# Eight-core encoder block: the keys' stage reordered in its first tile, its weights, its own tokens' pieces and its tables

## Chip, cores and metric

The kernel runs on the 8 cores of one Trainium2 chip, each on an eighth of the query tokens. The metric is the device time of the slowest core in microseconds (us). TensorE (PE) does the matmuls, VectorE (DVE) and ScalarE (ACT) the element-wise work, GpSimd (POOL) some more of it, and SyncE (SP) issues most transfers. POOL issues those that change float32 to bf16 on the way.

## Reference

```python
def reference(x, positions, ...):                 # x: 2 x 8192 x 1024, float32
    z = rms_norm(x, norm1_g) @ w_in
    u, v, c_q, c_kv, k_rope, gate_logits = split(z)        # 1024, 1024, 384, 256, 64, 2048
    y_a = gmlp_branch(u, v, ...)                  # mixes positions within chunks of 128
    y_b = mla_branch(c_q, c_kv, k_rope, positions, ...)
    gates = sigmoid(gate_logits).reshape(B, S, 2, D)
    x = x + (gates[:, :, 0] * y_a + gates[:, :, 1] * y_b) @ w_out
    return x + conv_gated_mlp(x, ...)

def mla_branch(c_q, c_kv, k_rope, positions, ...):
    q  = rms_norm((rms_norm(c_q) @ w_uq), per head)         # 8 heads of 128 + 64
    kv = rms_norm(c_kv) @ w_ukv                             # 8 heads of 128 keys + 128 values
    k  = rms_norm(concat(k_nope, k_rope shared by the heads))
    q, k = rotate the last 64 of each by cos/sin(positions * inv_freq)
    return softmax(q k / sqrt(192)) v @ w_b_o               # dense, both directions
```

## The kernel before

Each core owns 2048 query tokens (and 2 halo tokens) of one batch entry, and works out keys and values for all 8192 tokens of that entry by itself. The program has these stages, each engine with a queue of its own written out by hand: keys (about the first 380 us of the trace), queries (to about 480 us), the two halo tokens, attention (the longest), the gMLP branch, the gated merge and the feed-forward part. The change lies in the keys' stage and its seams alone.

**Keys' stage.** The 8192 tokens come as 16 tiles of 512 (`NT = 16`). Tiles 3, 6, 9 and 12 (`OWNT`) are the core's own tokens, which also need the query projection. Tile `t` goes through: `load_x` (POOL, 1 MB written as bf16 into one of four buffers), `x_squares` (POOL four, DVE two, ACT two of the 8 slices), `ones_x` (PE, sum over channels), `rstd_x` (ACT: logarithm and two exponentials into `rx[t % 2]`), `proj_r` and `proj_c` (PE, with `wK`), `k_rope_in` (DVE, rotary part times `rx`), `sqr` (POOL), `sums_kr`, `sum_c` (PE), `rstd_c` (ACT), `kv_norm` (DVE). In the following loop turn four steps `j` make keys and values: `make_k` and `make_v` (PE, weights `wkv`) write bank pairs 4/5 and 6/7 in turn, `k_squares` (ACT) squares the keys, `k_copy` (DVE) and `v_copy` (DVE or ACT) copy to three staging buffers `kst`, `vst_k`, and SP stores these to `kT_keep`, `v_keep`. `k_copy(n)` needs the store of `n - 3` landed. PE's `make_k(n + 1)` needs the bank pair that `k_copy(n)` frees; `proj_q(t, 0)` needs the one of `k_copy(n + 1)`.

In this text T(t) is the time at which PE runs `sums_kr(t)`; in loop turn t that is PE's halfway point.

**Tables.** `tables(0)` and `tables(1)` turn positions into angles on DVE and into sines on ACT (`cosines` on DVE finishes them). SP then cuts them up for each tile (`table_tile`, four transfers of 64 KB), and at the end of the stage copies the own tokens' parts into `tabq` (`TQ_PARTS`, 24 transfers), which the queries' stage waits for (`d_tq`).

**Own tokens' pieces.** The normalised input of the own tokens is worked out again from its float32 form and kept in device memory for later stages. For each own tile there are four pieces `m = 4 i ... 4 i + 3`: SP's `own_load(m)` brings 512 KB of float32 into one of two buffers `xf`, `x_norm(m)` multiplies by gain and `rx` (pieces 0 and 1 on DVE, 2 and 3 on POOL), and SP's `keep(m)` stores it. `own_load(m)` waits for `x_norm(m - 2)`. `rstd_x(t)` two tiles after an own tile writes the buffer `rx` that the last piece reads, and waits for it: `e.wait_ge(a_xn, xnc(4 * OWNT.index(t - 2) + 3))`.

**Weights.** `wK` (1.5 MB) and later `wQ` (1.5 MB) pass through one float32 buffer `wst` and are scaled by the norm's gain on DVE and ACT (`scale_w`); `wkv` is loaded by POOL.

Of the kernel before, what the change touches and what calls it, by code (L numbers as in the profile page):

```python
# [90 lines left out]
def k3(ap, k):  # L91
    return ap.rearrange("p (k n) -> p k n", k=k)


def build():
# [400 lines left out]
    def sp_prog(e):  # L496
# [37 lines left out]
        def store_v(n):  # L534
# [4 lines left out]
                    for r0, src in ((0, cosP), (32, cosP), (64, sinP), (96, sinP)) for i, p in enumerate(OWNT)]  # L539
        TQ_PARTS += [(tabq[r0:r0 + 32, 2048 + i:2049 + i], src[32 * i:32 * i + 32, 2048:2049])  # L540
                     for r0, src in ((0, cosP), (32, cosP), (64, sinP), (96, sinP)) for i in range(2)]

        e.dma_start(out=wst, in_=k3(wK_d, 8)).then_inc(d_wst, 16)
        tab_part(0, 1024)
        tab_part(1024, NP4)
        e.wait_ge(w_sc, 2)
        e.dma_start(out=wst, in_=k3(wQ_d, 8)).then_inc(d_wst, 16)
        e.wait_ge(t_cos, 1)
        e.wait_ge(t_act, 3)
        table_tile(0)  # L550
# [4 lines left out]
        for t in range(1, NT + 1):  # L555
            for j in range(4):
                store_k(4 * t - 4 + j)
                store_v(4 * t - 4 + j)
                if t in OWNT and j < 2:
                    m = 4 * OWNT.index(t) + j  # L560
                    keep(m)
                    own_load(m + 2)
                if t - 1 in OWNT and j < 2:
                    keep(4 * OWNT.index(t - 1) + 2 + j)
                if t + 1 in OWNT and j < 2:
                    own_load(4 * OWNT.index(t + 1) + j)
                if j == 1 and t + 2 < NT:
                    table_tile(t + 2)
                if t >= 15:
                    if t == 15 and j == 0:  # L570
                        e.wait_ge(a_prj, 15)
                    for x in range(3):
                        out, src = TQ_PARTS[12 * (t - 15) + 3 * j + x]
                        e.dma_start(out=out, in_=src).then_inc(d_tq, 16)
                if t % 4 == 0 and j == 0:
                    e.wait_ge(a_rt, t)
                    cs = slice((t - 4) * 512, t * 512)
                    e.dma_start(out=RT[64:128, cs], in_=RT[0:64, cs]).then_inc(d_rt, 16)
            if t == 13:
                own_load(16)  # L580
                own_load(17)
            if t == 14:
                keep(16)
                keep(17)
# [52 lines left out]
    def pe_prog(e):  # L637
# [55 lines left out]

        def make_v(n):
            kk = slice(n * 128, (n + 1) * 128)
            b = turn("v", n)
            for half in range(2):
                inst = chain(e, PB[b + half], [(kvnT[:, c, kk], wkv[:, c, 1024 + half * 512:1536 + half * 512]) for c in range(2)])
            inst.then_inc(a_v, 1)
# [326 lines left out]
        sums(BL, 1, 7)  # L1026
        u_halo()
        v_chunk(2)
        e.wait_ge(d_cst, 16)
        e.wait_ge(p_ln, 2 * H)  # L1030
        for half in range(2):
            inst = e.matmul(PB[6 + half], lhsT=ones, rhs=wsT[:, half * 512:(half + 1) * 512], start=True, stop=True)
# [137 lines left out]
    def act_prog(e):  # L1170
# [95 lines left out]
        def scale_w(w, ks, n):  # L1266
# [3 lines left out]
                inst = act(w[:, k, :], wst[:, k, :], AF.Identity, scale=col("n1g", k))  # L1270
            inst.then_inc(w_sc, 1)

        scale_w(wK, range(4, 8), 16)
        tables(0)
        x_squares(0)
        tables(1)
        rstd_x(0)
        x_squares(1)
        c_squares(0)
        rstd_c(0)  # L1280
        for t in range(1, NT):
            n = 4 * t - 4
            rstd_x(t)
            k_squares(n)
            v_copy(n)
            if t < NT - 1:
                x_squares(x_next(t)[0])
            k_squares(n + 1)
            c_squares(t)
            if t in OWNT:  # L1290
                q_squares(2 * OWNT.index(t))
            k_squares(n + 2)
            v_copy(n + 2)
            rstd_c(t)
            if t in OWNT:
                q_squares(2 * OWNT.index(t) + 1)
                q_eps(OWNT.index(t))
            if t == 13:
                rstd_x(HALO)
                x_squares(14)  # L1300
            k_squares(n + 3)
            if t == 13:
                q_squares(8)
                q_eps(4)
            if t == 1:
                scale_w(wQ, range(8), 32)
        for j in range(4):
            k_squares(4 * NT - 4 + j)
            if j % 2 == 0:
# [150 lines left out]
    def dve_prog(e):  # L1460
# [24 lines left out]
        tt(qgs, col("qgBC"), col("sgn"), ALU.mult)  # L1485
        tt(kgs, col("kgBC"), col("sgn"), ALU.mult).then_inc(v_const, 1)

        def tables(i):
            tc = TABS[i]
            if i == 1:  # L1490
                e.wait_ge(d_pos2, 64)
            ts(t_ang[:, tc], t_pk[:, tc], col("invf"), None, ALU.mult).then_inc(t_dve, 1)
            e.wait_ge(t_dve, 5 * i + 1)
            ts(t_pk[:, tc], t_ang[:, tc], 1.0 / TWO_PI, None, ALU.mult).then_inc(t_dve, 1)
            e.wait_ge(t_dve, 5 * i + 2)
            stt(t_r1[:, tc], t_pk[:, tc], -C1, t_ang[:, tc], ALU.mult, ALU.add).then_inc(t_dve, 1)
            e.wait_ge(t_dve, 5 * i + 3)
            stt(t_ang[:, tc], t_pk[:, tc], -C2, t_r1[:, tc], ALU.mult, ALU.add).then_inc(t_dve, 1)
            e.wait_ge(t_dve, 5 * i + 4)
            ts(t_r1[:, tc], t_ang[:, tc], PI_SAFE, -PI_SAFE, ALU.min, ALU.max).then_inc(t_dve, 1)  # L1500

        def cosines(i):
            tc = TABS[i]
            e.wait_ge(t_act, 3 * (i + 1))
            ts(cosP[:, tc], t_ang[:, tc], -2.0, 1.0, ALU.mult, ALU.add).then_inc(t_cos, 1)

        e.wait_ge(d_wst, 16)
        inst = None
        for k in range(4):
# [82 lines left out]
                inst = stt(k3(xn[m % 2], 2)[:, k, :], k3(xf[m % 2], 2)[:, k, :], col("n1g", m % 4 * 2 + k), rx[OWNT[m // 4] % 2])  # L1592
            inst.then_inc(a_xn, 1)

        e.wait_ge(d_pos, 64)
        tables(0)
        tables(1)
        x_squares(0)
        cosines(0)
        k_rope_in(0)  # L1600
        cosines(1)
        kr_sums(0)
        x_squares(1)
        kv_norm(0)
        rope_k(0)
        for t in range(1, NT):
            n = 4 * t - 4
            k_rope_in(t)
            k_copy(n)
            if t in OWNT:  # L1610
                x_norm(4 * OWNT.index(t))
            rope_k(t)
            k_copy(n + 1)
            if t in OWNT:
                x_norm(4 * OWNT.index(t) + 1)
            v_copy(n + 1)
            if t in OWNT:
                q_keep(2 * OWNT.index(t))
            kr_sums(t)
            if t < NT - 1:  # L1620
                x_squares(x_next(t)[0])
            k_copy(n + 2)
            kv_norm(t)
            if t in OWNT:
                q_keep(2 * OWNT.index(t) + 1)
            k_copy(n + 3)
            v_copy(n + 3)
            if t == 13:
                x_squares(14)
                q_keep(8)  # L1630
# [282 lines left out]
    def pool_prog(e):  # L1913
# [33 lines left out]
        def x_norm(m):  # L1947
# [10 lines left out]
            e.wait_ge(a_xn, xnc(m) - 1)  # L1958
            tt(o3, x3, rxs(t)[:, 0:n].unsqueeze(1).to_broadcast([128, ks, n]), ALU.mult).then_inc(a_xn, 1)

        load_x(0)
        e.wait_ge(d_xb[0], 16)
        load_x(1)
        x_squares(0)
        wload(wkv, wkv_d, 2, d_wkv)
        load_x(2)
        for t in range(NT):
            e.wait_ge(a_t, t + 1)
# [19 lines left out]
                x_norm(17)  # L1988
            if t in OWNT:
                x_norm(4 * OWNT.index(t) + 2)  # L1990
                x_norm(4 * OWNT.index(t) + 3)
        e.dma_start(out=ident, in_=ident_d).then_inc(d_halo, 16)
        phase_end(e, PH_KEYS)
        e.dma_start(out=wukT, in_=wukT_d, max_dma_last_dim=8192).then_inc(d_halo, 16)
        for pr in range(17):
# [7 lines left out]
            else:  # L2003
                tt(uq[o][0:64, 0:16], uq[o][0:64, 0:16], vq[o][0:64, 0:16], ALU.add).then_inc(q_add, 1)
            e.wait_ge(q_add, pr + 1)
            for i in two:
                j, h = QITEM[i]
                hf = (slice(0, 64), slice(64, 128))[j % 2]
# [209 lines left out]
```

## Time and profile before

| | |
|---|---|
| runs shown (three) | 2770.68, 2704.93, 2580.17 us; median 2704.93 |
| the profiled execution | 2583.92 us |
| its span, slowest core (core 6) | 2582.4 us (the others 2565.8 to 2580.1) |
| outside the span | 1.5 us |
| busy in the span: PE, DVE, ACT, POOL | 95%, 74%, 64%, 21% |
| keys' stage, first to last sums of rotary keys | T(0) 44.2 us, T(15) 361.3 us |

The span is cut in the profile in 40 slices of 64.6 us; the first six hold the keys' stage. An engine's digit there is its busy share in tenths. A line of the timeline gives start, duration, engine, line of the program, operation, what it writes and reads, and in brackets how long the engine had been idle before it and what ended that. SPq is SP's queue: its lines are the times in which it issues a transfer, not the transfer's own.

### The profile page before, as it was taken

Reading aid. Unit: us, or ns where it says so; the run is one execution under the profiler, and the core shown is the slowest. Engines: PE = TensorE matmul, PEld = TensorE weight load, DVE = VectorE, ACT = ScalarE, POOL = GpSimd, SP = SyncE. Lnnn points to the kernel's source line nnn. Section 1 sums busy time; section 2 is a strip of 40 time slices with the busy share of each in tenths; the row PEclk is TensorE's granted clock in tenths of the full one; section 3 lists DMA queues with packets and bytes.
Section 4 is the critical chain, followed back from the end, with each engine's and each line's share of the span. In section 5 each row is a group of like instructions: output and inputs, shape, how many; then the busy total and the mean of one; then the engine's idle time right before and its main releaser. Section 6 shows DMA issues by size and latency. Waiting matters only on the chain.

```text
span 2582.4 us, 56260 instructions; the slowest of 8 cores (2565.8 to 2582.4 us)
## 1 busy us (share of the span) xinstructions
PE 2442.9 (95%) x17783; PEld 1139.4 (44%) x17899; DVE 1911.5 (74%) x2179; ACT 1651.5 (64%) x1746; POOL 547.9 (21%) x462
## 2 busy tenths in 40 slices
PE   4889877799999999999999999999999999999999
PEld 1334432454444444444444444444555544444444
DVE  4667657599999999999999999955221277735981
ACT  3555547599999999999999999933111134412440
POOL 3455546400000000000000000013433224422440
PEclk8999999899999999999999999999999999999999
DMA  8988870442111120302112030040454226864754
GB/s 172 202 208 221 211 201 12 100 99 75 26 51 50 27 75 2 96 5 70 31 46 55 22 80 9 16 81 1 86 66 49 62 51 74 108 104 79 90 73 112
DMA packets 236871, 206.44 MB, mean 80 GB/s; under 512 B 110128, under 2 KB 191408, under 8 KB 236336
## 3 DMA queue, kind: packets, MB, share of 16 engines
q0 software_dynamic: 92368, 70.04, 20.3%
q1 hardware_dynamic: 144224, 132.80, 18.3%
q8 instruction: 160, 2.62, 0.4%
q14 instruction: 119, 0.97, 0.1%
HBM read 217.77 MB, written 46.66 MB: 102 GB/s over the span
## 4 chain that ended last, share of the span: by engine, by line
PE 80%; DVE 5%; DMA 5%; issue 3%; POOL 2%; ACT 2%; SPq 2%; DVEq 0%; POOLq 0%; ACTq 0%; another core or an unknown queue 0%
PE psum L335 29%; PE psum L899 9%; PE psum L901 8%; PE psum L920 8%; PE psum L903 8%; PE psum L929 8%; PE psum L1162 6%; DVE big L1463 3%; ACT big L1172 2%; DMA kT_keep<-big 2%; POOL big L1915 2%; PE psum L938 1%; PE psum L941 1%; DMA big<-xkv 1%; DMA big<-xn_keep 1%
## 5 line engine op out<-in xcount | busy, mean ns | idle before, releaser
L1172 ACT ACTIVATE big<-psum,big 128x1024 bf16<-128x1024 f32 (+3 forms) x1134 | 1201.2, 1113 | 264.7 <-PE psum L335 233.0
L335 PE MATMUL psum<-big 128*128 128x512 bf16 (+4 forms) x5688 | 1083.3, 346 | 113.5 <-DVE big L1550 30.0
L1472 DVE TENSOR_TENSOR big<-big 128x1024 f32<-128x1024 bf16 (+4 forms) x994 | 1118.8, 1202 | 30.1 <-ACT big L1172 24.6
L335 PEld LDWEIGHTS psum<-big 128*128 128x128 bf16 x5775 | 508.4, 98 | 674.6 <-issue 193.6
L1172 ACT ACTIVATE big<-psum 128x1024 bf16<-128x1024 f32 (+6 forms) x379 | 287.7, 787 | 470.9 <-PE psum L335 422.4
L1463 DVE SCALAR_TENSOR_TENSOR big<-psum,big 128x1023 f32<-128x1023 f32 (+5 forms) x435 | 356.3, 843 | 62.7 <-ACT big L1172 30.4
L899 PE MATMUL psum<-big 64*128 64x512 bf16 x1024 | 385.9, 377 | 1.0 <-DMA big<-kT_keep 0.7
L900 PE MATMUL psum<-big 64*128 64x512 bf16 x1024 | 386.2, 377 | 0.0
L902 PE MATMUL psum<-big 64*128 64x512 bf16 x1024 | 386.0, 377 | 0.0
L901 PE MATMUL psum<-big 64*128 64x512 bf16 x1024 | 386.0, 377 | 0.0
L904 PE MATMUL psum<-big 64*128 64x512 bf16 x1024 | 385.8, 377 | 0.0
L903 PE MATMUL psum<-big 64*128 64x512 bf16 x1024 | 385.8, 377 | 0.0
L1915 POOL TENSOR_TENSOR big<-big 128x512 bf16<-128x512 bf16 (+8 forms) x237 | 290.2, 1240 | 393.8 <-DVE big L1472 246.8
L1472 DVE TENSOR_TENSOR big<-psum,big 128x410 f32<-128x410 f32 (+4 forms) x206 | 101.3, 531 | 357.9 <-ACT big L1172 198.8
L929 PE MATMUL psum<-big 64*128 64x512 bf16 x1024 | 303.0, 376 | 0.7 <-PE psum L921 0.7
L920 PE MATMUL psum<-big 64*128 64x512 bf16 x1024 | 303.2, 376 | 0.5 <-PE psum L930 0.5
L921 PE MATMUL psum<-big 64*128 64x512 bf16 x1024 | 303.2, 376 | 0.0
L930 PE MATMUL psum<-big 64*128 64x512 bf16 x1024 | 303.0, 376 | 0.0
L2017 POOL DMA_DIRECT2D big<-wsT x1 | 0.7, 712 | 1100.0 <-PE psum L941 1100.0
L1172 ACT ACTIVATE big<-big 128x512 f32<-128x512 f32 (+7 forms) x202 | 157.8, 795 | 85.0 <-DVE big L1472 37.6
L899 PEld LDWEIGHTS psum<-big 64*128 64x128 bf16 x1024 | 96.4, 94 | 128.8 <-issue 15.6
L920 PEld LDWEIGHTS psum<-big 64*128 64x128 bf16 x1024 | 95.1, 94 | 124.6 <-issue 7.8
(92 smaller groups left out, 1812.4 us busy)
## 6 DMA issues: line engine op xcount, KB each, us to landing
big<-wup POOLq DMA_DIRECT2D x44, 512.0 KB, 6.1
big<-xkv POOLq DMA_DIRECT2D x16, 1024.0 KB, 14.1
kT_keep<-big SPq DMA_DIRECT2D x64, 256.0 KB, 6.6
v_keep<-big SPq DMA_DIRECT2D x64, 256.0 KB, 6.8
big<-kT_keep SPq DMA_DIRECT2D x64, 256.0 KB, 2.9
big<-kT_keep SPq DMA_DIRECT2D x128, 128.0 KB, 3.5
big<-v_keep SPq DMA_DIRECT2D x64, 256.0 KB, 3.9
big<-wdn POOLq DMA_DIRECT2D x16, 704.0 KB, 8.8
```

Source lines behind the costliest of these rows:

```text
L335: inst = e.matmul(out, lhsT=l, rhs=rh, start=(i == 0), stop=(i == len(pairs) - 1))
L899: e.matmul(sa, lhsT=RT[LO, ks], rhs=QR[LO, h, qx], start=True, stop=False, skip_group_check=True)
L900: e.matmul(sb, lhsT=RT[HI, ks], rhs=QR[HI, h, qx], start=True, stop=False, skip_group_check=True)
L901: e.matmul(sa, lhsT=KT[LO, ks], rhs=QN[LO, h, qa], start=False, stop=False, skip_group_check=True)
L902: e.matmul(sb, lhsT=KT[HI, ks], rhs=QN[HI, h, qc], start=False, stop=False, skip_group_check=True)
L903: e.matmul(sa, lhsT=KX[LO, ks], rhs=QX[LO, h, qx], start=False, stop=True, skip_group_check=True).then_inc(p_sa, 1)
L904: e.matmul(sb, lhsT=KX[HI, ks], rhs=QX[HI, h, qx], start=False, stop=True, skip_group_check=True).then_inc(p_s, 1)
L920: e.matmul(PB[4], lhsT=VV[LO, ks], rhs=prob(n)[LO, 0:512], start=first, stop=False, skip_group_check=True).then_inc(p_v1a, 1)
L929: e.matmul(PB[5], lhsT=VV[LO, ks], rhs=prob(n)[LO, 512:1024], start=False, stop=end, skip_group_check=True).then_inc(p_v2a, 1)
L1172: return e.activation(out=out, in_=in_, func=func, **kw)
L1463: return e.scalar_tensor_tensor(out=out, in0=in0, scalar=scalar, in1=in1, op0=op0, op1=op1)
L1472: return e.tensor_tensor(out=out, in0=in0, in1=in1, op=op)
```

## The change

- **Start.** SP fetches the first 1024 positions first, then the key weights, then the other positions. POOL loads the first tile only when those first positions have landed (`d_pos`). `wkv` comes in two parts, the keys' columns ahead of POOL's first squares, the values' columns behind them, on `d_cst`. DVE works out angles 0 ahead of scaling `wK`, and angles 1 behind `k_rope_in(0)`, in two parts (`tables_a`, `tables_b`); ACT works out sines 0 ahead of scaling `wK` and sines 1 behind `rstd_c(0)`.
- **Query weights.** Their load goes from before the tables to loop turn 1, behind the first keys' and values' stores; ACT scales them in loop turn 2 ahead of `rstd_c(2)`, where it did so at the end of loop turn 1.
- **Own pieces.** DVE's `x_norm` of pieces 0 and 1 moves behind `v_copy(n + 1)` and behind the second `q_keep`. POOL's piece 3 moves to the next loop turn. `keep` and `own_load` follow: steps j = 1, 2 where it was 0, 1; `keep` of piece 2 in turn t + 1, of piece 3 in turn t + 2. The first two `own_load` of all go from steps 0, 1 to steps 2, 3 of turn 2.
- **Own tables.** All 24 transfers are issued in loop turn 15, six a step, where it was three a step in turns 15 and 16.
- **Queries' stage.** POOL waits for the last stores before it writes the second rotated queries, as they lie on `kst` and `vst_k`.

```diff
@@ sp_prog
+        tab_part(0, 1024)
         e.dma_start(out=wst, in_=k3(wK_d, 8)).then_inc(d_wst, 16)
-        tab_part(0, 1024)
         tab_part(1024, NP4)
-        e.wait_ge(w_sc, 2)
-        e.dma_start(out=wst, in_=k3(wQ_d, 8)).then_inc(d_wst, 16)
...
-                if t in OWNT and j < 2:
-                    m = 4 * OWNT.index(t) + j
+                if t in OWNT and j in (1, 2):
+                    m = 4 * OWNT.index(t) + j - 1
                     keep(m)
                     own_load(m + 2)
-                if t - 1 in OWNT and j < 2:
-                    keep(4 * OWNT.index(t - 1) + 2 + j)
-                if t + 1 in OWNT and j < 2:
+                if t - 1 in OWNT and j == 1:
+                    keep(4 * OWNT.index(t - 1) + 2)
+                if t - 2 in OWNT and j == 0:
+                    keep(4 * OWNT.index(t - 2) + 3)
+                if t + 1 == OWNT[0] and j >= 2:
+                    own_load(j - 2)
+                elif t + 1 in OWNT[1:] and j < 2:
                     own_load(4 * OWNT.index(t + 1) + j)
+                if t == 1 and j == 0:
+                    e.wait_ge(w_sc, 2)
+                    e.dma_start(out=wst, in_=k3(wQ_d, 8)).then_inc(d_wst, 16)
...
-                if t >= 15:
-                    if t == 15 and j == 0:
+                if t == 15:
+                    if j == 0:
                         e.wait_ge(a_prj, 15)
-                    for x in range(3):
-                        out, src = TQ_PARTS[12 * (t - 15) + 3 * j + x]
+                    for x in range(6):
+                        out, src = TQ_PARTS[6 * j + x]
@@ act_prog
+        tables(0)
         scale_w(wK, range(4, 8), 16)
-        tables(0)
         x_squares(0)
+        rstd_x(0)
+        c_squares(0)
+        x_squares(1)
+        rstd_c(0)
         tables(1)
-        rstd_x(0)
-        x_squares(1)
-        c_squares(0)
-        rstd_c(0)
...
             v_copy(n + 2)
+            if t == 2:
+                scale_w(wQ, range(8), 32)
             rstd_c(t)
...
-            if t == 1:
-                scale_w(wQ, range(8), 32)
@@ dve_prog
+        tables_a(0)
+        tables_b(0)
         e.wait_ge(d_wst, 16)
...
-        e.wait_ge(d_pos, 64)
-        tables(0)
-        tables(1)
         x_squares(0)
         cosines(0)
         k_rope_in(0)
-        cosines(1)
+        tables_a(1)
         kr_sums(0)
         x_squares(1)
+        tables_b(1)
         kv_norm(0)
         rope_k(0)
+        cosines(1)
...
             k_copy(n)
+            rope_k(t)
+            k_copy(n + 1)
+            v_copy(n + 1)
             if t in OWNT:
                 x_norm(4 * OWNT.index(t))
-            rope_k(t)
-            k_copy(n + 1)
-            if t in OWNT:
-                x_norm(4 * OWNT.index(t) + 1)
-            v_copy(n + 1)
-            if t in OWNT:
                 q_keep(2 * OWNT.index(t))
...
                 q_keep(2 * OWNT.index(t) + 1)
+                x_norm(4 * OWNT.index(t) + 1)
@@ pool_prog
+        e.wait_ge(d_pos, 64)
         load_x(0)
         e.wait_ge(d_xb[0], 16)
         load_x(1)
+        wload(wkv[:, :, 0:1024], wkv_d[:, 0:1024], 2, d_wkv)
         x_squares(0)
-        wload(wkv, wkv_d, 2, d_wkv)
+        wload(wkv[:, :, 1024:2048], wkv_d[:, 1024:2048], 2, d_cst)
         load_x(2)
...
                 x_norm(4 * OWNT.index(t) + 2)
-                x_norm(4 * OWNT.index(t) + 3)
+            if t - 1 in OWNT:
+                x_norm(4 * OWNT.index(t - 1) + 3)
...
+            if pr == 1:
+                for i in range(3):
+                    e.wait_ge(d_kst[i], KST_AT[i])
+                    e.wait_ge(d_vst[i], KST_AT[i])
```

## Rows read from the trace of the kernel before

**Rows 1.** The page: PE's busy tenths in 40 slices of the span.
```profile
PE   4889877799999999999999999999999999999999
```
**Rows 2.** Busy time by stretch: each engine's busy us and count, then clock, DMA share, GB/s.
```profile
160.00:180.00 20.00, 14.59 (x85) 6.09 (x86) 12.24 (x15) 6.93 (x9) 6.92 (x7) 0.83 1.03 239
180.00:200.00 20.00, 19.25 (x120) 8.82 (x121) 13.69 (x16) 12.58 (x16) 18.43 (x13) 1.00 0.53 171
```
**Rows 3.** Timeline of POOL, DVE, PE and ACT over the first 56 us.
```profile
1.57 0.84 POOL L1935 DMA_DIRECT2D big<-xkv  x1 [0.89 <-POOLq L96]
...
19.81 1.55 DVE L1468 TENSOR_SCALAR big<-big 128x1024 f32<-128x1024 int32 x2 [5.09 <-DMA big<-posp]
...
20.32 5.03 PE L335 MATMUL psum<-big 128*128 128x512 bf16 x16 [20.32 <-DMA big<-xkv]
...
21.53 4.03 POOL L1915 TENSOR_TENSOR big<-big 128x512 bf16<-128x512 bf16 x4
...
33.81 3.16 ACT L1172 ACTIVATE big<-big 128x1025 f32<-128x1025 f32 x3 [0.84 <-DVE big L1469]
...
34.46 6.47 PE L335 MATMUL psum<-big 128*128 128x512 bf16 x16 [9.11 <-DVE big L1472]
...
38.11 1.28 ACT L1172 ACT_TABLE_LOAD   x1 [1.14 <-PE psum L335]
...
39.41 0.69 ACT L1172 ACTIVATE big<-psum,big 128x512 f32<-128x512 f32 x1
...
52.50 0.69 ACT L1172 ACTIVATE big<-psum,big 128x512 f32<-128x512 f32 x1 [4.60 <-PE psum L335]
```
**Rows 4.** Timeline of PE: the sums of tiles 2, 3, 5 and 6.
```profile
82.72 0.24 PE L712 MATMUL psum<-big 128*128 128x1 bf16 x4
...
108.99 0.24 PE L712 MATMUL psum<-big 128*128 128x1 bf16 x4
...
147.58 0.24 PE L712 MATMUL psum<-big 128*128 128x1 bf16 x4
...
173.92 0.24 PE L712 MATMUL psum<-big 128*128 128x1 bf16 x4
```
**Rows 5.** The chain that ended last, 0 to 420 us: start, us, what.
```profile
68.88 4.73 ACT big L1172 x9
...
152.50 13.68 DMA kT_keep<-big
```
**Rows 6.** Timeline of DVE and PE ahead of own tile 6.
```profile
159.91 5.20 DVE L1463 SCALAR_TENSOR_TENSOR big<-big 128x512 bf16<-128x512 f32 x4
...
166.27 1.22 DVE L1550 CAST big<-psum 128x1024 bf16<-128x1024 f32 x1 [1.17 <-DMA kT_keep<-big]
...
167.64 6.44 PE L335 MATMUL psum<-big 128*128 128x512 bf16 x16 [3.89 <-DVE big L1550]
```
**Rows 7.** Timeline of SP, POOL and ACT around own tile 6.
```profile
162.75 0.45 SPq L516 DMA_DIRECT2D big<-xkv  x1
...
179.62 3.11 POOL L1956 TENSOR_SCALAR big<-big 128x512 f32<-128x512 f32 x2 [13.06 <-DMA big<-xkv]
...
188.72 8.24 POOL L1915 TENSOR_TENSOR big<-big 128x1024 bf16<-128x1024 f32 x6
...
201.59 0.68 ACT L1172 ACTIVATE big<-psum,big 128x512 f32<-128x512 f32 x1
```
**Rows 8.** DMA issues, 60 to 361 us: count, KB each, median us to landing.
```profile
big<-xkv SPq DMA_DIRECT2D x16, 512.0 KB, 12.0
```
**Rows 9.** Timeline of SP and DVE at the stage's end.
```profile
360.54 0.46 SPq L532 DMA_DIRECT2D kT_keep<-big  x1
...
384.63 2.80 SPq L574 DMA_DIRECT2D big<-big  x3
...
379.28 1.23 DVE L1550 CAST big<-psum 128x1024 bf16<-128x1024 f32 x1 [0.60 <-ACT big L1172]
...
391.44 4.62 DVE L1463 SCALAR_TENSOR_TENSOR big<-psum,big 64x16 f32<-64x16 f32 x8 [8.93 <-DMA big<-big]
```

More of the change, by code:

```diff
@@ L695, in make_v @@
             kk = slice(n * 128, (n + 1) * 128)
+            if n == 0:
+                e.wait_ge(d_cst, 32)
             b = turn("v", n)
@@ L1028, in pe_prog @@
         v_chunk(2)
-        e.wait_ge(d_cst, 16)
+        e.wait_ge(d_cst, 48)
         e.wait_ge(p_ln, 2 * H)
@@ L1486, in dve_prog, with tables_a @@
         tt(kgs, col("kgBC"), col("sgn"), ALU.mult).then_inc(v_const, 1)
-        def tables(i):
+        def tables_a(i):
             tc = TABS[i]
-            if i == 1:
-                e.wait_ge(d_pos2, 64)
+            e.wait_ge(d_pos2 if i else d_pos, 64)
             ts(t_ang[:, tc], t_pk[:, tc], col("invf"), None, ALU.mult).then_inc(t_dve, 1)
@@ L1494, in tables, with tables_b @@
             ts(t_pk[:, tc], t_ang[:, tc], 1.0 / TWO_PI, None, ALU.mult).then_inc(t_dve, 1)
+        def tables_b(i):
+            tc = TABS[i]
             e.wait_ge(t_dve, 5 * i + 2)
```

## The prediction

> **What bounds the kernel now.** I read the page first: PE is at 9 tenths from the ninth slice on, and below that in the first eight, which hold the keys' and the queries' stage [rows 1]. Only there can a reordering give time back, and what it gives arrives at the end nearly whole, since PE is busy behind it. Next the stretches by 20 us: around own tile 6 PE is busy 14.6 of 20 us while the transfers' share is 1.03, and in the next 20 us PE is at 19.3 while that share is 0.53 [rows 2]. So the stage is held neither by PE nor by transfers throughout; they take turns. Then the start, engine by engine [rows 3], the sums of each tile as a clock [rows 4], the chain that ended last [rows 5], and what ended each wait [rows 6, 7]. Four places lose time:
> - The start. The first tile lands at 20.3 us, PE's first 16 matmuls are done at 25.4, and then PE idles 9.1 us until 34.46, because `x_squares(0)` stands on DVE behind both sets of angles [rows 3].
> - The scaling of the query weights on ACT, which the chain shows as a piece of 4.73 us [rows 5].
> - The own tiles. T(5) to T(6) is 173.92 - 147.58 = 26.3 us, T(2) to T(3) 108.99 - 82.72 = 26.3 us [rows 4]. Ahead of T(6) DVE's `k_copy(21)` starts at 166.27 and PE waits 3.89 us for it, then runs its 16 matmuls in 6.44 us [rows 6], at a granted clock that falls to 0.83 over the 20 us. In the next stretch, at clock 1.00, 120 instructions take 19.25 us [rows 2]; 36 of them are the small ones of the sums (1.2 us), so a matmul of 512 columns takes 0.215 us, and 16 take 3.5.
> - The end. DVE waits 8.93 us for the last tables [rows 9].
>
> I make the sum against the profiled execution: span 2582.4 us, 2583.92 with what lies around it. That is near the fastest of the three runs shown (2580.17) and 121 us under their median 2704.93, whose other two runs are 4.7% and 7.2% above it; the forecast is for an execution like the profiled one.
>
> **Start.** (a) First positions ahead of the key weights: SP issued eight position transfers in 4.93 us, 0.62 each, so four go out between 1.5 and 4.0, and I take them landed at 6.4, since the other small load, `cols`, took 2.6 us. DVE's angles 0 take 5.0 us without POOL beside them (two, two and one instruction of 0.77, 1.24 and 0.7 us) and then end near 11.4, under cover of the tile's load. (b) The first tile's load waits for those positions, so it goes out at 6.4 instead of 1.57 [rows 3]. That costs between 0 (the tile and the same 2.5 MB of SP's share the engines, and the total stays; it ended at 20.3) and 4.8 us (the whole delay). I take 0.5, nearer to the first, because the tile needed 18.7 us from issue to landing [rows 3] where the tile loads of this stage need 14.1 in the median: it spent that time sharing with the work that now goes ahead of it. (c) `x_squares(0)` on DVE then comes right behind the tile's landing. What is late next is POOL: it issues `load_x(1)` and two `wkv` parts (0.78 and 1.17 us) and then squares for 4.03 us [rows 3], done at 20.8 + 2.0 + 4.0 = 26.8. `ones_x(0)` moves from 34.46 to about 27.3, 7 us earlier, and with less idle time before it PE may run it somewhat faster. (d) Sines 1 now stand between `rstd_c(0)` and `rstd_x(1)`. The path is: `k_rope_in(0)` near 34, POOL's `sqr`, the sums, `rstd_c(0)` near 39.5; on DVE angles 1 end near 42.5; then ACT: table load 1.28, sines 3.16, table load 1.28 again [rows 3], so `rstd_x(1)` starts near 48.3 instead of 52.50: 4.2 us earlier. `k_squares(0)`, which before still waited 1.2 us for PE behind that, follows directly and gains up to 5.6. I take -5 for the start, from -8 (all of (c)) to 0.
>
> A row beside a page: the table load takes 1.28 us and the next activation starts 1.30 us after it started [rows 3]. The Trainium skill (ScalarE: Activation LUTs, What ACT_TABLE_LOAD costs) gives about 2.66 us for a switch, a drain with it. By the page the two switches that (d) adds would cost 5.3 us where the row says 2.6, and the start would gain 2.7 us less. The trace doesn't show that drain here, so the row stands.
>
> **Query weights.** The 4.3 us on ACT (eight of about 0.53) leave the end of turn 1, where PE waited 3.4 us behind them, and enter turn 2 ahead of `rstd_c(2)`. I walk that turn: `rstd_c` normally starts some 3.6 us after T(t) and `k_squares(n + 3)` at T(t) + 6.25; both come later, `k_copy(n + 3)` ends 3.4 us later than its usual T(t) + 8.7, and PE needs the bank pair it frees. So turn 1 gains 4 and turn 2 loses 3.3. The load itself, 1.5 MB, now lies in SP's queue ahead of the store of keys 1, which `k_copy(4)` needs some 12 us later; it took 10.8 us before. Cover is thin: 0 to 3 us, I take 0.5.
>
> **Own tile 3.** `own_load(0)` and `(1)` leave SP's queue from in front of the store that `k_copy(9)` waits for, and `x_norm(0)` (about 2.8 of the 5.20 us of four such instructions [rows 6]) leaves DVE's way to it. Both holds go at once. The 26.3 us become 16.3 + 3.5 + the 3.3 of the line above, 23.1: 3.2 gained. `x_norm(0)` fits where DVE idled 5.4 us for ACT. POOL's shorter turn 3 gives about 1 us behind it (PE had waited 0.95 and 1.19 us for POOL in turns 3 and 4).
>
> **Own tiles 6, 9, 12.** Here the move of `x_norm` alone doesn't help: with it in front, DVE was ready at 165.1 and still waited 1.17 us for the store of keys 18 [rows 6], issued at 152.50 and landed 13.68 us later [rows 5]. In front of that store in SP's queue stand two own loads of 512 KB, two stores and the four tables of the next tile, and `own_load(4)` and `(5)` stay at steps 0 and 1. Without `x_norm` DVE waits 4 us instead of 1.2, to the same moment. `keep` of piece 3 now comes into that queue too: 256 KB, 0.5 us. So +0.5 each, +1.5 in all, between -15 and +3.
> The Trainium skill (DMA: Bandwidth & Descriptors, Queues, rings and completion order) says that on each DMA engine descriptors of one queue are consumed in ring order and queues take turns packet by packet. By that rule a store is held by all that SP issued before it, whoever waits less on DVE. The 13.68 us for 256 KB agree [rows 5].
>
> **Piece 3 on POOL.** This adds an order: `own_load(2)` of a tile goes out behind `x_norm(0)`, at about T + 0.7 where it was T - 11.2 (162.75 against 173.92) [rows 4, 7]. POOL's piece 2 waits for it, and behind POOL's wait stand `sqr`, `x_squares` and `load_x` of the next turn. An own load takes 12.0 us in the median [rows 8], 6.7 to 16.9 in single cases. I take 10, since the share was low behind T(6) [rows 2]. Piece 2 takes 3.11 + 0.1 + 2.35 = 5.6 us and ends at T + 16.3; before, POOL was free at T + 17.2 (its `sqr` is in the row at 188.72, behind 2.35 us) [rows 7], and PE did not wait. Then 5.9 us of `sqr` and squares, 0.8, 1.3, and piece 3 runs from T + 24.4 to T + 30. ACT wants to write the buffer at 201.59, T + 27.7 [rows 7]. So `rstd_x(t + 2)` is held 2 us, from 0 to 4, and PE passes it on, as its banks hang on it. In turns 8 and 11, and less in 5: +5 in all. In turn 14 there is room.
>
> **End.** SP issues without a gap from 360.54 to 387.4: 16 stores, 24 table pieces and one more [rows 9], 0.65 us each. The same 41 go out after the change; only their order differs. With six pieces a step SP is through with tile 15 at 360.5 + 19 to 21.5 = 380 to 382, and only then issues the store of keys 60, 6.5 to 8.5 us later than before. It lands 2.9 us later, and `k_copy(63)`, at 379.28 before [rows 9], has to wait for it until 383 to 385. The stage's barrier moves from 382.7 to 386 to 388.4. The tables have landed by then, so the 8.93 us are gone, but the first rotation starts at 388 to 390.3 instead of 391.44, and ACT and PE haven't worked ahead for it, which they had by some 3 us. Net -1, between -9 (SP isn't the bound after all) and +3. POOL's new waits for the last stores (landed by 390) end before its second sum can start: 0.
>
> **Sum.** -5 - 4 + 0.5 (weights in turn 1) - 3.2 - 1 + 1.5 + 5 - 1 = -7.2. 2583.9 - 7.2 = 2576.7, say 2577; with the smaller doubts 2568 to 2585.
>
> **Rivals.**
> - A: the own tiles 6, 9 and 12 lose their stall. If the stores land some 3 us earlier because the `keep`s and later own loads spread out, PE's 3.9 us and the 2.9 us of slow clock go, three times, less what is left of the wait: -16 against my +1.5. 2577 - 17 = 2560. For it: T(5) to T(6) is 6.5 us above 16.3 + 3.5. Against it: what stands ahead of that store doesn't change.
> - B: the end gives its whole wait, as SP gets ahead in tile 15. 2577 - 8 = 2569. Against it the unbroken issuing.
> - C, slower than before: own loads issued at T + 0.7 take 16.9 us. Then piece 2 ends at T + 23.3, POOL's `sqr` is 4 to 5 us too late for PE in each turn behind an own tile, and piece 3 holds `rstd_x` 3.7 us more in three. 4 x 5 + 3 x 3.7 = 31 in place of my 5: 2603. It decides from a landing time of about 11 us, and the median of before is 12.0 [rows 8]; against it, those loads then went out into a full queue, and now into an emptier one.
> - D: the start gives nothing, as the first tile lands 4.8 us later: 2582.
>
> **Chances.** Forecast 0.5, A 0.13, B 0.1, C 0.17, D 0.1. The forecast's own range is 2568 to 2585. The range to hold 8 in 10 takes in B, D, most of A and the lower half of C: 2560 to 2599. About 2% (52 us) is what a measurement of this kernel tells from no change; no case reaches it. For what I haven't thought of: faster 0.03, within 0.94, slower 0.03.
>
> **What would show it.** In the profile after: `ones_x(0)` near 27 us; three loads of tables ahead of `rstd_x(1)`, that at 48; T(2) some 9 us earlier and T(3) 12; a wait of DVE for a keys' store ahead of T(6), T(9), T(12) of about 4 us, PE's wait as before; POOL's wait for an own load ending near T + 10; ACT's `rstd_x` of tiles 8 and 11 behind POOL; no wait of DVE for tables at the end, but one of `k_copy(63)` for a store. The forecast is wrong if that store isn't late, if PE doesn't wait ahead of T(6), or if POOL's pieces come later than said.

## The result, and the profile after

The changed kernel takes 2573.2 us in the median of 10 runs (2571.04 to 2684.87), the kernel before 2581.76 (10 runs, 2578.59 to 2804.19). The ratio is 0.9976, 95% interval 0.9967 to 0.9986: 6 us gained, between 3.6 and 8.5. In some executions one die runs at a lower clock and is slower, so ratios are of the undisturbed executions alone (the medians above are of all ten), and where it happened in a profile (piece 3 with 2 on POOL, piece 3 on DVE) the turns given are those of the other die. The forecast was 7.2 us. The total is right; two of its terms were wrong by 6 to 8 us and cancelled, which the turns show.

The page of the changed kernel, slowest core; PE's busy tenths stand beside [rows 1].

```profile
span 2570.3 us, 56388 instructions; the slowest of 8 cores (2554.9 to 2570.3 us)
...
PE   4898877799999999999999999999999999999999
```

The eighth slice is still at 7 and the ninth at 9: a gain of some microseconds is too small to show in slices of 64 us, and behind the eighth the tenths are the same. The start, on the timelines of POOL, DVE, PE and ACT (start, us, engine; in brackets the idle time and what ended it), answers to [rows 3]:

```profile
6.67 1.18 POOL L1943 DMA_DIRECT2D big<-xkv  x1 [5.98 <-DMA big<-posp]
...
6.14 1.55 DVE L1475 TENSOR_SCALAR big<-big 128x1024 f32<-128x1024 int32 x2 [2.16 <-DMA big<-posp]
...
21.60 5.44 PE L335 MATMUL psum<-big 128*128 128x512 bf16 x16 [21.60 <-DMA big<-xkv]
28.53 3.61 PE L335 MATMUL psum<-big 128*128 128x512 bf16 x16 [1.48 <-POOL big L1923]
...
43.84 1.28 ACT L1179 ACT_TABLE_LOAD   x1 [3.50 <-DVE big L1476]
45.14 3.16 ACT L1179 ACTIVATE big<-big 128x1025 f32<-128x1025 f32 x3
48.31 1.28 ACT L1179 ACT_TABLE_LOAD   x1
49.61 0.69 ACT L1179 ACTIVATE big<-psum,big 128x512 f32<-128x512 f32 x1
```

The first tile goes out 5.1 us later and lands 1.3 us later. PE's second group starts at 28.53 instead of 34.46 and takes 3.61 us at a granted clock of 1.00, where it took 6.47 us at 0.55 behind 9.1 us of idleness. The way to `rstd_x(1)`, the last line, then passes both table loads, as forecast.

Turn 1, on the timeline of DVE, then the chain that ended last (start, us, what), then PE:

```profile
74.26 1.23 DVE L1561 CAST big<-psum 128x1024 bf16<-128x1024 f32 x1 [5.55 <-DMA kT_keep<-big]
```
```profile
58.20 15.96 DMA kT_keep<-big
```
```profile
75.63 5.74 PE L335 MATMUL psum<-big 128*128 128x512 bf16 x16 [4.62 <-DVE big L1561]
```

The query weights were issued at 55.33 and landed after 12.6 us. The store of keys 1, 256 KB, issued 2.9 us behind them and awaited by `k_copy(4)`, landed after 16 us. The 1.5 MB stood in front of it.

Own tile 6, timeline of DVE, POOL and ACT, answers to [rows 6, 7]. The last two lines are the same thing for tile 3, two turns behind it:

```profile
160.75 1.23 DVE L1561 CAST big<-psum 128x1024 bf16<-128x1024 f32 x1 [0.29 <-DMA kT_keep<-big]
161.89 1.21 DVE L1568 CAST big<-psum 128x1024 bf16<-128x1024 f32 x1
163.14 2.45 DVE L1470 SCALAR_TENSOR_TENSOR big<-big 128x512 bf16<-128x512 f32 x2
...
177.18 3.11 POOL L1964 TENSOR_SCALAR big<-big 128x512 f32<-128x512 f32 x2 [12.81 <-DMA big<-xkv]
...
133.65 2.35 POOL L1923 TENSOR_TENSOR big<-big 128x1024 bf16<-128x1024 f32 x1
...
136.09 0.69 ACT L1179 ACTIVATE big<-psum,big 128x512 f32<-128x512 f32 x1 [3.31 <-POOL big L1923]
```

On this core DVE waits 0.3 us for the store, not 4, and PE has no stall ahead of T(6) = 165.57. POOL's wait for piece 2 ends at T + 11.6. Piece 3 of tile 3 holds ACT's `rstd_x(5)` by 3.31 us.

The end, timeline of SP and DVE, answers to [rows 9]:

```profile
371.95 0.51 SPq L532 DMA_DIRECT2D kT_keep<-big  x1
...
373.65 0.53 SPq L532 DMA_DIRECT2D kT_keep<-big  x1
...
376.08 1.22 DVE L1561 CAST big<-psum 128x1024 bf16<-128x1024 f32 x1 [5.28 <-DMA kT_keep<-big]
...
381.43 0.48 DVE L1470 SCALAR_TENSOR_TENSOR big<-psum,big 64x16 f32<-64x16 f32 x2 [2.12 <-ACT big L1179]
```

The wait for tables is gone. In its place `k_copy(63)` waits 5.28 us for the store of keys 60, which SP issued at 371.95 and which landed after 4.0 us (the one at 373.65 is of keys 61).

### The profile page after: what moved, and what is told of

Read it like the earlier page. It is cut to its first block, busy times and chain, and to the rows that moved or that the text cites. A ratio compares the mean times of both kernels' runs of the same rounds, so it can differ in the third digit from the quotient of the medians.

```text
span 2570.3 us, 56388 instructions; the slowest of 8 cores (2554.9 to 2570.3 us)
## 1 busy us (share of the span) xinstructions
PE 2441.0 (95%) x17899; PEld 1140.8 (44%) x17899; DVE 1910.8 (74%) x2179; ACT 1653.4 (64%) x1748; POOL 549.5 (21%) x464
## 3 DMA queue, kind: packets, MB, share of 16 engines
q0 software_dynamic: 92656, 70.04, 20.4%
## 4 chain that ended last, share of the span: by engine, by line
PE 79%; DMA 5%; DVE 5%; POOL 4%; issue 3%; ACT 2%; SPq 1%; POOLq 0%; DVEq 0%; ACTq 0%
PE psum L335 27%; PE psum L906 9%; PE psum L908 8%; PE psum L910 8%; PE psum L927 8%; PE psum L936 8%; PE psum L1169 6%; DVE big L1470 3%; POOL big L1923 2%; ACT big L1179 2%; DMA big<-xkv 2%; PE psum L945 1%; DMA v_keep<-big 1%; DMA kT_keep<-big 1%; PE psum L948 1%
## 5 line engine op out<-in xcount | busy, mean ns | idle before, releaser
L906 PEld LDWEIGHTS psum<-big 64*128 64x128 bf16 x1024 | 96.4, 94 | 128.6 <-issue 16.7
## 6 DMA issues: line engine op xcount, KB each, us to landing
big<-xkv POOLq DMA_DIRECT2D x16, 1024.0 KB, 12.7
```

The source lines that it names most:

```text
L906: e.matmul(sa, lhsT=RT[LO, ks], rhs=QR[LO, h, qx], start=True, stop=False, skip_group_check=True)
```

## The experiments

Below, T(t) is the median of the cores in one profile of each kernel, and the length of a turn is T(t + 1) - T(t). "Held" turns are those two behind an own tile (4 to 5, 7 to 8, 10 to 11) that take over 19 us. Own turns are those that end in T(6), T(9), T(12); their column is the mean of the cores and of the three. The last column is T(15) to the first matmul of the halo stage, so the end and the queries' stage.

```
kernel                      ratio [95%]            T(1)  T(2)   T(3)   T(15)  own turn  held  behind T(15)
before                      1                      62.0  82.1  106.4  354.6    23.4    0/24   115.3
changed                     0.9976 [.9967,.9986]   57.2  80.1  103.2  344.4    21.0    4/24   114.7
own pieces alone            0.9973 [.9962,.9984]   61.0  81.8  102.3  350.2    20.8   18/24   114.5
end alone                   1.0004 [.9987,1.0021]  60.9  81.7  105.9  352.1    23.5    0/24   113.2
changed, DVE piece back     1.0000 [.9991,1.001]   57.3  80.2  107.5  356.2    23.6    2/24   112.9
changed, piece 3 with 2     1.0042 [1.0026,1.0059] 57.4  79.9  103.1  360.0    21.5    0/12   114.1
changed, weights early      0.9962 [.9949,.9975]   57.5  74.2   97.3  344.5    21.0   15/24   114.4
changed, piece 3 on DVE     0.9961 [.9945,.9976]   56.8  78.6  101.7  344.8    22.5    0/12   113.3
changed, tables half POOL   0.9959 [.9944,.9973]   57.5  80.5  103.6  350.7    21.4   10/24   108.8
the last three changes      0.9932 [.9918,.9946]   57.2  73.9   97.0  340.7    22.4    0/24   109.6
```

The kernels "changed" and "tables half POOL" issue the same up to turn 15, and their T(15) differ by 6.3 us, T(3) to T(12) by 178.7 against 182.3 us in the mean of the cores. So a single profile places the middle of the stage to some 4 us only; what follows rests on waits, on counts over cores, and on the ratios.

**Own pieces alone.** The kernel before with this edit:

```diff
             k_copy(n)
-            if t in OWNT:
-                x_norm(4 * OWNT.index(t))
             rope_k(t)
             k_copy(n + 1)
-            if t in OWNT:
-                x_norm(4 * OWNT.index(t) + 1)
             v_copy(n + 1)
             if t in OWNT:
+                x_norm(4 * OWNT.index(t))
...
                 q_keep(2 * OWNT.index(t) + 1)
+                x_norm(4 * OWNT.index(t) + 1)
...
-                x_norm(4 * OWNT.index(t) + 3)
+            if t - 1 in OWNT:
+                x_norm(4 * OWNT.index(t - 1) + 3)
```

and SP's `keep` and `own_load` as in the changed kernel, but for the first two loads.

> The kernel before with the own pieces' part alone (x_norm on DVE and POOL, keep and own_load moved; the first two own loads of all stay in steps 0 and 1). Theory: this part is what shortens the turns of own tiles 6, 9 and 12 by 2 to 3.5 us each and lengthens the turn two behind by about 1, so T(13) comes 5 to 9 us earlier than before, and the ratio is 0.9965 to 0.998. Rival (that of the record): those turns stay, as the store of the keys is late whatever DVE does, and the turn two behind costs 1 to 3 us each: T(13) within 2 us or later, ratio 0.999 to 1.001.

Measured: ratio 0.9973, a gain as large as that of the whole change. Own turns take 20.8 us for 23.4, so the rival, which is the record's, falls in its main point: these turns do not stay. But the turn two behind takes 19.8 for 16.8, three times the 1 us of the theory and at the upper end of the rival's price, and T(13) comes 4.2 us earlier, short of the 5 to 9 expected. In this profile the three own turns give 7.9 us and the three turns two behind take 9.0; what stays is the turn to T(3), 20.5 us for 24.3. T(3) is 102.3 us, earlier than in the changed kernel (103.2): there the start's gain is spent on the weights' load and on the scaling in turn 2.

**DVE's piece back.**

```diff
             k_copy(n)
+            if t in OWNT:
+                x_norm(4 * OWNT.index(t))
             rope_k(t)
             k_copy(n + 1)
             v_copy(n + 1)
             if t in OWNT:
-                x_norm(4 * OWNT.index(t))
```

> The changed kernel with DVE's piece 0 back ahead of rope_k; all else of the own pieces stays moved. Theory: what shortened own turns 6, 9 and 12 is its place on DVE: the store of the keys lands only shortly after DVE is ready without the piece (0.3 us in the slowest core's turn 6), so with the piece in front the copy is late by 2 to 3 us, PE stalls and its clock falls: the four own turns get 2 to 5 us longer each (23 to 25 us where it is 20.4 to 23.2), and the ratio to the kernel before is 1.000 to 1.004. Rival: it is the later own loads and keeps that let the keys' store land sooner (about 10 us after issue instead of 13.7); with those kept, DVE's place counts under 1.5 us a turn and the ratio is 0.997 to 0.999.

Measured: 1.0000, so the gain of the changed kernel is gone. Turn 2 to 3 takes 27.3 us for 23.2, the other own turns 23.3, 23.0 and 24.4 for 20.6, 21.2 and 20.4. Its timeline ahead of T(3), DVE and PE:

```profile
96.80 5.20 DVE L1470 SCALAR_TENSOR_TENSOR big<-big 128x512 bf16<-128x512 f32 x4
101.93 1.21 DVE L1561 CAST big<-psum 128x1024 bf16<-128x1024 f32 x1
...
103.39 5.30 PE L335 MATMUL psum<-big 128*128 128x512 bf16 x16 [2.75 <-DVE big L1561]
```

DVE goes from the four instructions to the copy without waiting for any store, and PE stalls 2.75 us and then needs 5.30 for what takes 3.61 without a stall. Two instructions on DVE cost the own turn 2 to 4 us. The same reading over all cores shows what the record had wrong. The figures are means over the 24 copies ahead of T(6), T(9), T(12), in us; "free" is when DVE is done with what stands in front of the copy, counted like "landed" and "copy" from the issue of the store that the copy needs:

```
kernel                      free   landed  copy   copies that wait for the store
before                      12.5   12.2    12.7    7 of 24
end alone                   12.5   11.8    12.7    6 of 24
changed, DVE piece back     12.8   11.8    12.9    2 of 24
changed                     10.0   10.8    11.0   18 of 24
changed, tables half POOL   10.1   11.4    11.5   20 of 24
```

Before, the store was mostly in time, but only by 0.5 to 1.0 us, and DVE came last. With the piece gone DVE is free 2.4 to 2.8 us earlier and waits for the store in most cases (0.9 us in the mean in the changed kernel), and the store itself lands 0.4 to 1.4 us sooner than in the rows with the piece in front. Why it does, no run separates. The copy is 1.2 to 1.9 us sooner, and from the copy to the sums takes 5.0 us instead of 5.6 to 5.8, at a mean granted clock of 0.97 instead of 0.81 to 0.85.

**Piece 3 back with piece 2 on POOL.**

```diff
                 x_norm(4 * OWNT.index(t) + 2)
-            if t - 1 in OWNT:
-                x_norm(4 * OWNT.index(t - 1) + 3)
+                x_norm(4 * OWNT.index(t) + 3)
```

> The changed kernel with piece 3 on POOL back in the own tile's turn, right behind piece 2. Theory: the last piece in the next turn is what holds rstd_x two tiles behind (ACT waited 3.3 us for POOL in turn 5 of the slowest core); put back, that wait goes, but POOL's sqr of the next turn waits for two pieces whose loads now come late: own_load(3) lands near T + 22, so the turn behind an own tile gets 4 to 9 us longer, four times, and the kernel 10 to 25 us slower than the changed one (ratio to before 1.001 to 1.007). Rival: the loads land soon enough, the turn behind loses under 2 us, and the gain of the turns 6, 9, 12 is lost or kept without regard to it: ratio 0.996 to 0.999.

Measured: 1.0042, 17 us slower than the changed kernel. No turn is held, but each turn right behind an own tile takes 23.4 to 23.8 us for 20.2 to 20.6. Its timeline, POOL and PE (core 1):

```profile
115.71 3.12 POOL L1964 TENSOR_SCALAR big<-big 128x512 f32<-128x512 f32 x2 [13.31 <-DMA big<-xkv]
118.97 2.36 POOL L1923 TENSOR_TENSOR big<-big 128x1024 bf16<-128x1024 f32 x1
121.56 3.28 POOL L1964 TENSOR_SCALAR big<-big 128x512 f32<-128x512 f32 x2 [0.23 <-POOL big L1923]
...
128.59 0.24 PE L719 MATMUL psum<-big 128*128 128x1 bf16 x4 [4.46 <-POOL big L1923]
```

With T(3) = 103.81 the load of piece 2 lands at T + 11.9; two pieces behind it keep `sqr` back and PE waits 4.46 us for it. Later loads without a later piece 3 are a loss: this is the price of rival C, met by this order and avoided by the change's.

**Query weights early.**

```diff
+        e.wait_ge(w_sc, 2)
+        e.dma_start(out=wst, in_=k3(wQ_d, 8)).then_inc(d_wst, 16)
         e.wait_ge(t_cos, 1)
...
-                if t == 1 and j == 0:
-                    e.wait_ge(w_sc, 2)
-                    e.dma_start(out=wst, in_=k3(wQ_d, 8)).then_inc(d_wst, 16)
```

> The changed kernel with the load of the query weights back ahead of the tables; its scaling stays in turn 2. Theory: in the changed kernel the 1.5 MB stand in SP's queue ahead of the store of keys 2, so that k_copy(5) waited 5.6 us for it (landing 16 us) and PE 4.6 us at a slower clock afterwards; without them T(2) comes 5 to 7 us earlier than in the changed kernel (T(1) to T(2) 16 to 18 us where it is 22.8 in the median of the cores), T(3) 4 to 7 us earlier, and about 4 to 6 us of it reach the end: 8 to 13 us under the kernel before (ratio 0.995 to 0.997). Rival: the engines are full in that stretch whatever the order (DMA share 0.9 and more), so the load only moves its contention into the start, the first and second tile land later, T(1) comes 4 us later and the end stays where the changed kernel has it (ratio 0.9976).

Measured: the first half of the theory holds, turn 1 to 2 takes 16.7 us for 22.8, T(1) doesn't move, and T(3) is 5.9 us earlier. (What the expectation calls keys 2 and `k_copy(5)` are keys 1 and `k_copy(4)`.) Of the end, 0.9962 against 0.9976 with overlapping intervals says that between nothing and all of it arrives. In this profile T(15) is where the changed kernel has it: 15 of 24 turns were held, against 4 and 10 in the two profiles of the same order. A held turn and the own turn behind it take 41.6 us together, one that isn't held 39.0.

**Piece 3 on DVE.**

```diff
             kv_norm(t)
+            if t - 1 in OWNT:
+                x_norm(4 * OWNT.index(t - 1) + 3)
             if t in OWNT:
                 q_keep(2 * OWNT.index(t) + 1)
```

with POOL's piece 3 dropped and the counts to match.

> The changed kernel with piece 3 of the own tiles on DVE, behind kv_norm of the next turn, instead of on POOL. Theory: ACT's rstd_x two tiles behind an own tile was held by POOL's piece 3 for up to 3.3 us (twice 2.8 us of DVE against 5.6 of POOL, and no POOL queue in front of it); without it the turns 5, 8 and 11 take 16.5 to 17.5 us and T(13) comes 3 to 7 us earlier than in the changed kernel, ratio 0.993 to 0.9965. Rival: the hold only gave the transfers time to catch up; without it the keys' stores are late in turns 6, 9 and 12 by as much, those turns grow by 2 to 4 us each, T(13) and the ratio stay (0.997 to 0.9985).

Measured: both have a part. T(13) stays within 1 us of the changed kernel's, as the rival says, and the ratio lies where the theory has it. No turn is held and those turns take 16.8 us; but DVE then waits 2.2 us in the mean for the keys' store ahead of an own tile, in 12 cases of 12, and the own turn takes 22.5 us for 21.0 and 21.4. Together 39.3 us, against 38.8 (not held) and 41.5 (held) of the changed kernel. The hold does give the transfers time, about 1.5 us of its 3 to 4. The ratio, 0.9961, doesn't separate it from the changed kernel.

**End alone.** In the kernel before, the 24 transfers in turn 15 and POOL's wait.

```diff
-                if t >= 15:
-                    if t == 15 and j == 0:
+                if t == 15:
+                    if j == 0:
                         e.wait_ge(a_prj, 15)
-                    for x in range(3):
-                        out, src = TQ_PARTS[12 * (t - 15) + 3 * j + x]
+                    for x in range(6):
+                        out, src = TQ_PARTS[6 * j + x]
```

> The kernel before with the end part alone (all 24 table transfers in turn 15, POOL's waits for the stores). Theory: SP issues without a gap either way; the wait of 8.9 us on DVE goes and one of about 5 us of k_copy(63) for the store of keys 60 comes, the barrier moves 5 us later: the first rotation starts 0 to 2 us earlier relative to T(15), ratio 0.999 to 1.001. Rival: what is seen at the end is worth the wait that it removes, 6 to 9 us: ratio 0.9965 to 0.998.

Measured: 1.0004, from 0.9987 to 1.0021. The wait of 8.9 us is gone and no gain can be told: 3.4 us at most. `k_copy(63)` waits 3.2 to 3.8 us for its store on every core. Its timeline of DVE:

```profile
383.36 1.22 DVE L1550 CAST big<-psum 128x1024 bf16<-128x1024 f32 x1 [3.53 <-DMA kT_keep<-big]
...
388.71 0.48 DVE L1463 SCALAR_TENSOR_TENSOR big<-psum,big 64x16 f32<-64x16 f32 x2 [2.12 <-ACT big L1172]
```

**Half of the tables from POOL.** The changed kernel with the edit below; the first hunk is SP's, the second POOL's, behind its last turn, and DVE and PE wait for the larger count.

```diff
-                    for x in range(6):
-                        out, src = TQ_PARTS[6 * j + x]
+                    for x in range(3):
+                        out, src = TQ_PARTS[3 * j + x]
...
+        e.wait_ge(a_prj, 15)
+        e.wait_ge(t_cos, 2)
+        e.wait_ge(t_act, 6)
+        for out, src in TQ_PARTS[12:]:
+            e.dma_start(out=out, in_=src).then_inc(d_wuq, 16)
```

> The changed kernel with the last 12 of the 24 own-table transfers issued by POOL, which idles 25 us at the stage's end, and 12 by SP in turn 15. Theory: SP's queue sets the end in both kernels (41 issues of 0.65 us); with 12 fewer in it the store of keys 60 is in time, k_copy(63) waits under 1 us, the barrier comes 20.5 to 22 us behind T(15) as in the kernel before (26.5 in the changed one), the tables are there, and the kernel gains 4 to 7 us on the changed one: ratio to before 0.995 to 0.9965. Rival: the queries' stage then starts with nothing worked ahead and its own chain takes back what the barrier gives, or POOL's transfers land late: under 2 us gained, ratio 0.997 to 0.998.

Measured: 0.9959 (its interval overlaps the changed kernel's), and 108.8 us behind T(15) for 114.7. Its timeline, POOL and DVE:

```profile
358.69 5.98 POOL L2008 DMA_DIRECT2D big<-big  x12
...
376.75 1.23 DVE L1561 CAST big<-psum 128x1024 bf16<-128x1024 f32 x1 [0.76 <-ACT big L1179]
```

`k_copy(63)` waits for no store. On the slowest core PE is past the barrier 22.5 us behind T(15) where the changed kernel needs 26.6. So it is SP's issuing that set the end in the changed order, and taking issues off it is what pays; that it did so in the order of before too is argued from the unbroken issuing [rows 9] and from "end alone", not run. The Trainium skill (DMA: Bandwidth & Descriptors, Issuing engines are not separate DMA queues) says that a second issuing engine saves only the issuing time. That is what is gained here: SP issues 12 transfers of 0.6 us fewer, 7 us, and 5.9 of them show behind T(15).

**The three together.**

> The three together: query weights loaded early, piece 3 on DVE, half of the tables from POOL. Theory: in the changed kernel the early weights' 6 us were given back in turns 5, 8 and 11 because POOL's piece 3 paces them; with that gone they add up: 8 to 16 us under the changed kernel, ratio to before 0.991 to 0.995. Rival: from T(3) on the transfers pace the stage (share 0.9 and more), so the first two bring nothing together and only the end's gain is left: ratio 0.995 to 0.997.

Measured: 0.9932 (0.9918 to 0.9946), 17.5 us under the kernel before and, with intervals apart, 11 us under the changed one, in the middle of the theory's 8 to 16. It is the fastest version here. No turn is held, T(3) to T(12) takes 178.4 us in the mean of the cores (178.7 and 182.3 in the two profiles of the changed order), so the early weights' 6 us are not given back there, and the end gives its 5. Its edits are those of the three experiments together.

## Why the prediction was right in sum, point by point

Its terms beside what the profiles give. For before, the mean of the profiles of "before" and "end alone", the same up to turn 15; for after, of "changed" and "tables half POOL". The last row is the mean of "changed" and of "end alone" against "before". The row T(3) to T(12) is uncertain by some 3 us.

```
term                                       forecast   measured
start, at T(1)                               -5         -4.0
turn 1 to 2: scaling out, weights' load in   -4 + 0.5   +2.4
turn 2 to 3: own tile 3, scaling in          -3.2       -1.1
T(3) to T(12), with the hold and POOL        +5.5       -2.6
T(12) to T(15)                                0         -0.4
end and queries                              -1         -1.4
sum                                          -7.2       -7.1
```

That the sum agrees is luck: the weights' row missed by 6 us one way, the row T(3) to T(12) by 8 the other.

- **Start: right**, and its steps to within some 1.3 us. The first tile's delay cost 1.3 us where 0.5 was taken, and that runs through: `ones_x(0)` started at 28.53 and not near 27, and `rstd_x(1)` at 49.61 where the record had 48.3, behind the table load and the sines that it names. No run has the start alone; its gain is read from T(1), 56.8 to 57.5 us in the seven kernels with it and 60.9 to 62.0 in the three without. The Trainium skill (ScalarE: Activation LUTs, What ACT_TABLE_LOAD costs) adds a drain to a table load; none shows here either, as the activation again stands 1.30 us behind the load's start.
- **Query weights: right mechanism, mis-sized.** Moving the scaling gives what it should: with the load early, turn 1 to 2 takes 16.7 us for 20.5, and turn 2 to 3 is 2.7 us longer with it (23.2 against 20.5 in "own pieces alone"). The term that failed is the load in SP's queue, "0 to 3 us, I take 0.5": 6.1 us, on the slowest core a wait of DVE of 5.55 us, and behind it PE's 16 matmuls in 5.74 us at a granted clock of 0.62. The record took 12 us as the time that the store has, and the load's own 10.8 us as its length. But the load now took 12.6 us and the store 16, landing 6.2 us behind the load and together with the tile load, its value store and the four tables that were issued up to 3.6 us behind it. With the weights early the same store landed after 4.0 us.
- **Own tile 3: half.** The turn came out at 23.2 us, the record said 23.1. The gain was 1.1 and not 3.2, because the 26.3 us of before were those of the slowest core; the median core had 24.3.
- **Own tiles 6, 9, 12: wrong.** The step that failed is "without `x_norm` DVE waits 4 us instead of 1.2, to the same moment". It read one copy, on the one core where the store happened to be later than DVE. In 17 of 24 cases DVE was later, and the store, at 12.2 us behind its issue in the mean, did not stay at its moment either: it landed at 10.8, and DVE waited 0.9 us for it. The piece in front of the copy cost those turns 2.4 us each, in the mean, which the run with only that piece put back returns (23.6 us for 21.0 and 21.4). Part of it is the piece being out of DVE's way, part the sooner store, part PE's higher clock behind a shorter stall; the table above has the sizes. Rival A named the gain and a sooner store, but for another reason: the run with the `keep`s and own loads spread and the piece in front has its store at 11.8 us and the long turns.
- **Piece 3 on POOL: right.** Forecast: piece 2 starts at T + 10.7, the hold 2 us, from 0 to 4. Seen in the changed kernel, all cores: piece 2 at T + 10.1 to 12.7, ACT waiting for POOL in each of the 24 turns two behind, 2.0 us or more in 20 and up to 3.3 in the held ones, where before it never did. The mean turn is 18.2 us, and 19.0 with half of the tables from POOL, for 16.8 and 16.3 in the two profiles of the order before, so 2 us. Turn 3 to 4 was not a gain of 1 but of 0.1 in the median core: POOL's pieces had not held PE there but in the slowest.
- **End: right.** SP's queue was the bound; `k_copy(63)` took over the wait, 5.28 us; -0.6 and -2.1 in the two pairs against the forecast -1. The whole wait, which rival B had gained, did not come: the part alone has a ratio of 1.0004.

Two signs that the record named came out against it: T(2) came 2 us earlier and not 9, T(3) 3 and not 12; and PE's wait ahead of T(6), T(9) and T(12) was 0.7 us in the mean (none on the slowest core ahead of T(6)), where it was 2.5 before. Each error alone would have moved the sum by 6 to 8 us; the range, 2560 to 2599, would have held both.

## What to carry to other kernels

Read a wait on all cores and all repetitions before costing it: a copy that waits for a transfer on the slowest core may wait for its own engine on most others, and then the instruction in front of it is the price. A load put ahead of a small store in the same queue can delay it by the load's whole length (16 us here for a store that took 4.0 without it); count how long the ring of buffers can go without the store. A wait that goes where an issuing queue is the bound comes back one step on; take issues off the queue, not reorder them.

## What the runs showed that was not expected

- The same instructions up to turn 15 gave T(3) to T(12) 178.7 us in one profile and 182.3 in another (mean of 8 cores), with 4 and 10 of 24 turns held. Which turns are held goes with the landing of single transfers: POOL's piece 2, which starts when its own load has landed, started at T + 11.4 to 12.7 ahead of the changed kernel's four held turns and at T + 10.1 to 11.6 ahead of the other twenty; with the weights early, at T + 11.4 to 13.9 ahead of the held ones and T + 10.4 to 11.1 ahead of the others.
- PE's clock makes a stall dearer than its length. 16 matmuls took 3.61 us at a granted clock of 1.00 (2.4 GHz) behind 1.5 us of idleness. Behind stalls of 2.75 and 4.62 us they took 5.30 us at a mean of 0.68 and 5.74 us at 0.62, between the two levels: part of the stretch ran at 1.2 GHz.
